# A sliding-window attention loop with interleaved conditioning tiles: the order of its units on three engines

## The chip, the cores and the metric

The kernel runs on one core of a Trainium2 chip. The metric is device time in microseconds (us), the median of several runs. The engines are named as the profile names them: PE is TensorE (PEld its weight loads), DVE is VectorE, ACT is ScalarE, POOL is GpSimd, and SP is the engine whose queue issues all DMA transfers. Each engine takes its own list of instructions in the written order and waits on semaphores that the other engines raise.

## The reference

The kernel computes one layer of a decoder trunk for a prompt of 1,024 tokens and eight single-token samples, all in 32-bit floats. Two head groups run side by side (RWKV-7 time mixing, and attention over a window of 128 keys with a sink per head), then an output projection and a gated feed-forward part with a causal convolution. Shift, scale and gate of both halves come from a conditioning vector. What this document is about is the attention of the prompt, and the conditioning product that is computed beside it:

```python
def _sink_attention(q, k, v, qpos, kpos, sinks):
    s = jnp.einsum('...qkgd,...skd->...kgqs', q, k, ...) * ATTN_SCALE
    ...
    s = jnp.where(valid[..., None, None, :, :], s, MASK_VALUE)
    m = jnp.maximum(jnp.max(s, axis=-1, keepdims=True), sink)
    e = jnp.exp(s - m)
    prob = e / (jnp.sum(e, axis=-1, keepdims=True) + jnp.exp(sink - m))
    return jnp.einsum('...kgqs,...skd->...qkgd', prob.astype(v.dtype), v)

mod = jax.nn.silu(c) @ P['w_ada'] + P['b_ada']      # 1024 -> 6 * 1024, for 9 rows of c
sh1, sc1, g1, sh2, sc2, g2 = jnp.split(mod[:, None, :], 6, axis=-1)
```

The prompt is cut into 8 blocks of 128 queries. A block sees its own 128 keys and the 128 before it (the first block only its own). There are 8 query heads in 2 groups of 4, and each group shares one key and value head.

## The kernel before

The kernel is one program of hand-ordered lists, one for each engine. The attention loop runs over the 8 query blocks (NT = 8, index i) after the input projection and before the chunked RWKV part. One block is two **units**, 2i and 2i + 1, one for each key head; a unit is 4 heads by 128 queries by 256 keys (128 keys in block 0).

The steps, by name and line, are these.

- PE: `scores(i)` (L751) makes the scores of both units of a block, 16 products into PSUM banks 0 to 3, once `mask_max` of both units of the block before has read these banks (semaphore `masked`). `turn_probs(u)` (L764) transposes a unit's probabilities into banks 4 and 5, once `normalise(u)` has written them and `move` has emptied the banks. `values(i)` (L777) makes the products with the values of both units into bank 6, once both units are moved. `ada_tiles(i)` (L932, products on L692) makes one row of the conditioning product, 512 columns for 9 rows of c, into bank 7 out of four weight tiles of 512 KB that SP loads; it waits until VectorE has taken the row before out of that bank (`mod_added`). `ada_turn(g)` (L696, products on L700) turns that row so that features lie on partitions, once ScalarE has copied it.
- ACT: `exps(u)` (L1388) makes the exponentials of a unit in four instructions and one for the sinks. `move(u)` (L1397) copies a unit's turned probabilities out of PSUM. `ada_out(g)` (L1333) copies the conditioning row out of bank 7 for `ada_turn`. `mixed_out(i)` (L1407) copies the attention output out of bank 6 (semaphore `mixed`).
- DVE: `mask_max(u)` (L2164) scales and masks a unit's scores into SBUF (L2172, which raises `masked`), takes the largest (L2174) and makes three small operations. `normalise(u)` (L2180) adds the sink to the sum, takes the reciprocal and scales the unit (L2184 to L2186). `modulation` (L2084, L2088) adds the bias to the turned conditioning row.

Each unit has one of four buffers S4 in turn. Into some iterations the tables called `FIRST` (L930, L1526, L2306) put pieces of the RWKV part that follows. On PE they are decay in iteration 1, rate in 2, norm in 3 and bonus in 5; there the piece comes first, waits for `mixed` of the block before because it writes banks 4 to 6, then come the conditioning tiles, and only after ScalarE or VectorE has taken the piece come the units. On ACT the pieces stand at the head of the iteration (sigmoids of decay and rate, the floor) or, marked 2, at its end, behind `mixed_out` (square and k_rate in iteration 2, a logarithm in 3, root and expr in 4, exps in 5). On DVE they stand at the end of the iteration: scan, kf (waits for k_rate), rkk, kk (waits for root), alpha, kappa and beta, ends for iterations 1 to 7; bonus stands at the head of iteration 5.

The order before, in iteration i:

- PE: `scores(i + 1)`; `ada_turn` of the row of iteration i - 1; `turn_probs(2i)` and `ada_tiles(i)` (with a piece: piece, `ada_tiles(i)`, `turn_probs(2i)`); `turn_probs(2i + 1)`; `values(i)`.
- ACT: `move(2i)`, `move(2i + 1)`, `exps(2i + 2)`, `exps(2i + 3)`, `ada_out`, `mixed_out(i)`.
- DVE: `modulation` of the row of iteration i - 1; `normalise(2i)`, `normalise(2i + 1)`, `mask_max(2i + 2)`, `mask_max(2i + 3)`, pieces.

After the loop PE turns the last row, and the attention of the samples begins: key transposes (L965), a copy on ScalarE, and the scores of the samples (L974), which wait for `mixed` of all blocks and for the last `modulation`. Then the RWKV part starts.

Of the kernel before, what the change touches and what calls it, by code (L numbers as in the profile page):

```python
# [43 lines left out]
NT = T // P  # L44
# [35 lines left out]
def build_program(nc, io):  # L80
    ctx = ExitStack()
    with ctx:
# [316 lines left out]
        ADA_A, ADA_B = 16, 32  # L399
# [285 lines left out]
        def _(pe):  # L685
# [10 lines left out]
            def ada_turn(g, bank, at):  # L696

                pe.wait_ge(s("ada_row"), g + 1)
                for i in range(4):
                    mm = nc.tensor.matmul(ps[:, bank, at + i * 9:at + i * 9 + 9], ada_row[:, i * P:(i + 1) * P],  # L700
                                          const("pick9"), start=True, stop=True)
                mm.then_inc(s("ada_turned"), 1)
# [48 lines left out]
            def scores(i):  # L751
                lo = P if i == 0 else 0
                if i >= 1:
                    pe.wait_ge(s("masked"), 2 * i)
                for j in range(4):
                    for kv in range(2):
                        h = slice(HD * kv, HD * kv + HD)
                        mm = nc.tensor.matmul(ps[:, 2 * kv + j // 2, (j % 2) * 2 * P + lo:(j % 2 + 1) * 2 * P],
                                              PT[h, 14 + j, PO + i * P:PO + (i + 1) * P],
                                              PT[h, 18, PO + (i - 1) * P + lo:PO + (i + 1) * P], start=True, stop=True)  # L760
                        if j == 3:
                            mm.then_inc(s("scored"), 1)

            def turn_probs(u):  # L764
                i = u // 2
                pe.wait_ge(s("probs"), u + 1)
                if u >= 1:
                    pe.wait_ge(s("probs_turned"), u)
                for j in range(4):
                    for kt in range(2):  # L770
                        if i == 0 and kt == 0:
                            continue
                        mm = nc.tensor.transpose(ps[:, 4 + j // 2, ((j % 2) * 2 + kt) * P:((j % 2) * 2 + kt + 1) * P],  # L773
                                                 S4[:, u % 4, j, kt * P:(kt + 1) * P], ident)
                mm.then_inc(s("probs_turns"), 1)

            def values(i):  # L777
                pe.wait_ge(s("probs_turned"), 2 * i + 2)
                if i >= 1:
                    pe.wait_ge(s("mixed"), i)  # L780
                else:
                    pe.wait_ge(s("kvrow_ready"), 1)
                kts = (1,) if i == 0 else (0, 1)
                for j in range(4):
                    for kt in kts:
                        for kv in range(2):
                            mm = nc.tensor.matmul(ps[HD * kv:HD * kv + HD, 6, j * P:(j + 1) * P],
                                                  VA[:, i - 1 + kt, HD * kv:HD * kv + HD], PR[:, kv, j, kt, :],
                                                  start=(kt == kts[0]), stop=(kt == 1))
                mm.then_inc(s("valued"), 1)  # L790
# [146 lines left out]

            pe.wait_ge(mod_ready, 1)
            scores(0)
            for i in range(NT):  # L940
                if i + 1 < NT:
                    scores(i + 1)
                g = ADA_A // 4 + i
                if i >= 1:
                    ada_turn(g - 1, 7, 0)
                if i in FIRST:
                    piece, taken = FIRST[i]
                    pe.wait_ge(s("probs_turned"), 2 * i)
                    pe.wait_ge(s("mixed"), i)
                    piece_of(piece, 0, 0)  # L950
                    ada_tiles(i)
                    pe.wait_ge(*nth(taken, 1))
                    turn_probs(2 * i)
                else:
                    turn_probs(2 * i)
                    ada_tiles(i)
                turn_probs(2 * i + 1)
                values(i)
            ada_turn((ADA_A + ADA_B) // 4 - 1, 7, 0)
            def sample_attention(n):  # L960

                if n == 0:
# [352 lines left out]
        def _(act):  # L1315
# [17 lines left out]
            def ada_out(g, bank):  # L1333
                act.wait_ge(ada_used, 4 * (g + 1))
                if g >= 1:
                    act.wait_ge(s("ada_turned"), g)
                nc.scalar.activation(ada_row[:], ps[:, bank, :], ACT.Copy).then_inc(s("ada_row"), 1)
# [50 lines left out]
            def exps(u):  # L1388
                i = u // 2
                lo = P if i == 0 else 0  # L1390
                act.wait_ge(s("maxed"), u + 1)
                for j in range(4):
                    nc.scalar.activation(S4[:, u % 4, j, lo:], S4[:, u % 4, j, lo:], ACT.Exp, bias=nm[:, u % 4, j:j + 1],  # L1393
                                         accum_out=den[:, u % 4, j:j + 1])
                nc.scalar.activation(sk[:, u % 4, :], sk[:, u % 4, :], ACT.Exp).then_inc(s("exped"), 1)

            def move(u):  # L1397
                i = u // 2
                act.wait_ge(s("probs_turns"), u + 1)
                if u >= 2:  # L1400
                    act.wait_ge(s("valued"), i)
                kt = slice(1, 2) if i == 0 else slice(0, 2)
                nc.scalar.activation(PR[:, u % 2, :, kt, :],
                                     ps[:, 4:6, :].rearrange("p b (j k c) -> p (b j) k c", k=2, c=P)[:, :, kt, :],
                                     ACT.Copy).then_inc(s("probs_turned"), 1)
# [130 lines left out]
            for i in range(NT):  # L1536
                first(i, 1)
                move(2 * i)
                move(2 * i + 1)
                if i + 1 < NT:  # L1540
                    exps(2 * i + 2)
                    exps(2 * i + 3)
                ada_out(ADA_A // 4 + i, 7)
                mixed_out(i)
                first(i, 2)

# [513 lines left out]
        def _(dve):  # L2060
# [103 lines left out]
            def mask_max(u):  # L2164
                i, kv, v, b = u // 2, u % 2, u % 4, u % 2
                lo = P if i == 0 else 0
                dve.wait_ge(s("scored"), u + 1)
                if u >= 4:
                    dve.wait_ge(s("probs_turns"), u - 3)
                win = const("window")[:, lo:].unsqueeze(1).broadcast_to([P, 4, 2 * P - lo])  # L2170
                sc = ps[:, 2 * b:2 * b + 2, :].rearrange("p b (j k) -> p (b j) k", j=2)[:, :, lo:]
                nc.vector.scalar_tensor_tensor(S4[:, v, :, lo:], sc, SCALE, win, ALU.mult, ALU.add).then_inc(s("masked"), 1)  # L2172
                dve.wait_ge(s("masked"), u + 1)
                link(nc.vector.tensor_reduce(mx[:, v], S4[:, v, :, lo:], AX.X, ALU.max))  # L2174
                a = PARAM_AT["sinks"][0] + 4 * kv
                link(nc.vector.tensor_tensor(mx[:, v], mx[:, v], par[:, a:a + 4], ALU.max))
                link(nc.vector.tensor_tensor(sk[:, v], par[:, a:a + 4], mx[:, v], ALU.subtract))
                nc.vector.tensor_scalar(nm[:, v], mx[:, v], -1.0, None, ALU.mult).then_inc(s("maxed"), 1)

            def normalise(u):  # L2180
                i, v = u // 2, u % 4
                lo = P if i == 0 else 0
                dve.wait_ge(s("exped"), u + 1)
                link(nc.vector.tensor_tensor(den[:, v], den[:, v], sk[:, v], ALU.add))  # L2184
                link(nc.vector.reciprocal(rd[:, v], den[:, v]))
                nc.vector.tensor_tensor(S4[:, v, :, lo:], S4[:, v, :, lo:],  # L2186
                                        rd[:, v].unsqueeze(2).broadcast_to([P, 4, 2 * P - lo]),
                                        ALU.mult).then_inc(s("probs"), 1)
# [121 lines left out]
            for i in range(NT):  # L2310
                if i >= 1:
                    modulation(ADA_A + 4 * i - 4, 4, 7).then_inc(s("mod_added"), 1)
                if i == 5:
                    piece_of("bonus", 0, 0)
                normalise(2 * i)
                normalise(2 * i + 1)
                if i + 1 < NT:
                    mask_max(2 * i + 2)
                    mask_max(2 * i + 3)
                for piece in FIRST.get(i, []):  # L2320
                    piece_of(piece, 0, 0)
# [529 lines left out]
```

## Time and profile before

| | |
|---|---|
| median of 3 runs | 1526.52 us (1525.4 to 1528.94) |
| the profiled execution's own time | 1524.38 us |
| its span, first to last instruction | 1522.6 us |
| mean granted TensorE clock over the span | 0.962 |
| busy share of the span | PE 91%, PEld 84%, DVE 60%, ACT 39%, POOL 19% |
| the attention loop, from the first `normalise` to the sample scores | 296.17 to 415.64 us, 119.47 us |

A busy share is an average over stages. In the stretch of the attention loop the profile's slices show PE, DVE and ACT busy in part, one after the other, and no engine full. In the rows below times are us from the span's start; a duration behind the name of a tile is the mean of one instruction in ns, where a row says so. PEclk 1.00 is the level of 2.4 GHz and 0.50 that of 1.2 GHz; a stretch between the two has some of each.

### The profile page before, as it was taken

Reading aid. Unit: us, or ns where it says so; the run is one execution under the profiler, and the core shown is the slowest. Engines: PE = TensorE matmul, PEld = TensorE weight load, DVE = VectorE, ACT = ScalarE, POOL = GpSimd, SP = SyncE. Lnnn points to the kernel's source line nnn. Section 1 sums busy time; section 2 is a strip of 40 time slices with the busy share of each in tenths; the row PEclk is TensorE's granted clock in tenths of the full one; section 3 lists DMA queues with packets and bytes.
Section 4 is the critical chain, followed back from the end, with each engine's and each line's share of the span. In section 5 each row is a group of like instructions: output and inputs, shape, how many; then the busy total and the mean of one; then the engine's idle time right before and its main releaser. Section 6 shows DMA issues by size and latency. Waiting matters only on the chain.

```text
span 1522.6 us, 28088 instructions
## 1 busy us (share of the span) xinstructions
PE 1380.8 (91%) x12232; PEld 1284.5 (84%) x12232; DVE 912.9 (60%) x1201; ACT 594.5 (39%) x814; POOL 291.3 (19%) x296
## 2 busy tenths in 40 slices
PE   4799999777678988889978999999999999999996
PEld 1699999644467877579867999999999999999996
DVE  2743323457557777752479877777877766343455
ACT  3312212275455453421255444433444434333332
POOL 0000000000022201302415332333333310020123
PEclk7899999899889999999999999999999999999998
DMA  9332111234100002013221311222212237745361
GB/s 344 135 98 70 56 42 50 87 146 161 61 3 3 5 4 68 30 70 126 79 89 47 116 61 66 84 83 84 83 57 70 84 117 254 279 163 175 118 221 68
DMA packets 60345, 150.62 MB, mean 99 GB/s; under 512 B 7144, under 2 KB 29176, under 8 KB 59312
## 3 DMA queue, kind: packets, MB, share of 16 engines
q1 hardware_dynamic: 60224, 148.84, 28.0%
q8 instruction: 96, 1.57, 0.4%
q14 instruction: 25, 0.20, 0.0%
HBM read 124.19 MB, written 23.02 MB: 97 GB/s over the span
## 4 chain that ended last, share of the span: by engine, by line
PE 75%; DVE 14%; ACT 6%; DMA 3%; issue 2%; SPq 1%; DVEq 0%; ACTq 0%
PE ps L711 17%; PE ps L1301 16%; PE ps L1222 16%; PE ps L1232 9%; PE ps L816 4%; DMA raw<-ada 2%; PE ps L1156 2%; PE ps L1125 1%; PE ps L692 1%; DVE Z L2582 1%; ACT S L1393 1%; PE ps L773 1%; SPq L499 1%; PE ps L700 1%; PE ps L1177 1%
## 5 line engine op out<-in xcount | busy, mean ns | idle before, releaser
L711 PE MATMUL ps<-XS,spl 128*128 128x344 f32 x1872 | 296.9, 321 | 7.4 <-DVE XS L2112 7.4
L711 PEld LDWEIGHTS ps<-XS,spl 128*128 128x128 f32 x1872 | 295.6, 189 | 8.2 <-issue 7.1
L1301 PE MATMUL ps<-XS,OPS 128*128 128x344 f32 x1056 | 169.0, 320 | 0.1
L1301 PEld LDWEIGHTS ps<-XS,OPS 128*128 128x128 f32 x1056 | 166.7, 188 | 0.8 <-DVE XS L2642 0.4
L1222 PE MATMUL ps<-XT,OPS 128*128 128x344 f32 x960 | 160.6, 319 | 0.2 <-DVE OPS L2609 0.2
L1232 PE MATMUL ps<-XS,OPS 128*128 128x344 f32 x960 | 158.4, 320 | 0.0
L1232 PEld LDWEIGHTS ps<-XS,OPS 128*128 128x128 f32 x960 | 153.2, 188 | 0.0
L1222 PEld LDWEIGHTS ps<-XT,OPS 128*128 128x128 f32 x960 | 152.5, 188 | 0.5 <-DVE OPS L2609 0.5
L1222 PE MATMUL ps<-XS,OPS 128*128 128x344 f32 x720 | 122.0, 323 | 5.1 <-DVE OPS L2609 5.1
L2105 DVE TENSOR_TENSOR spl<-raw,spl 128x1024 fp32r<-128x1024 f32 x26 | 31.8, 1226 | 154.7 <-ACT spl L1352 154.7
L1222 PEld LDWEIGHTS ps<-XS,OPS 128*128 128x128 f32 x720 | 116.3, 190 | 5.3 <-DVE OPS L2609 5.3
L2582 DVE SCALAR_TENSOR_TENSOR Z<-U,par,Z 128x1023 f32<-128x1023 f32 x88 | 116.3, 1322 | 4.2 <-ACT Z L1765 1.7
L1352 ACT ACTIVATE spl<-raw 128x1024 fp32r<-128x1024 f32 x26 | 27.5, 1061 | 204.2 <-PE ps L711 194.4
L1301 PE MATMUL ps<-XT,OPS 128*128 128x344 f32 x528 | 85.2, 320 | 0.0
L1301 PEld LDWEIGHTS ps<-XT,OPS 128*128 128x128 f32 x528 | 83.7, 188 | 0.0
L2613 DVE TENSOR_TENSOR U<-ps,u 128x344 f32<-128x344 f32 x60 | 30.7, 514 | 71.7 <-PE ps L1222 71.0
L2635 DVE TENSOR_TENSOR OPS<-WR,OPS 128x1024 fp32r<-128x1024 f32 x22 | 27.4, 1246 | 73.8 <-ACT OPS L1846 73.8
L1156 PE MATMUL ps<-XS,spl 128*128 128x344 f32 x288 | 53.0, 335 | 7.2 <-DVE XS L2518 7.1
L2609 DVE TENSOR_TENSOR OPS<-TS,OPS 128x1024 fp32r<-128x1024 f32 x40 | 57.9, 1447 | 2.3
L692 PE MATMUL ps<-raw,cTs 128*32 128x512 f32 x192 | 36.4, 720 | 25.0 <-DMA raw<-ada 24.2
L1156 PEld LDWEIGHTS ps<-XS,spl 128*128 128x128 f32 x288 | 46.3, 192 | 13.6 <-DVE XS L2518 9.3
L1846 ACT ACTIVATE OPS<-WR 128x1024 fp32r<-128x1024 f32 x22 | 23.3, 1060 | 84.7 <-PE ps L1301 59.7
(373 smaller groups left out, 2243.6 us busy)
## 6 DMA issues: line engine op xcount, KB each, us to landing
raw<-ada SPq DMA_DIRECT2D x48, 512.0 KB, 5.1
raw<-up SPq DMA_DIRECT2D x34, 512.0 KB, 4.4
g_dram<-Z SPq DMA_DIRECT2D x22, 516.0 KB, 6.0
WR<-down SPq DMA_DIRECT2D x22, 512.0 KB, 5.0
WR<-down SPq DMA_DIRECT2D x11, 1024.0 KB, 4.8
raw<-w_in SPq DMA_DIRECT2D x20, 512.0 KB, 3.4
XF<-g_dram SPq DMA_DIRECT2D x28, 344.0 KB, 5.8
GR<-g_dram SPq DMA_DIRECT2D x16, 344.0 KB, 4.5
```

The source lines that it names most:

```text
L692: mm = nc.tensor.matmul(ps[strip, bank, :], cTs[:, k, :], raw[:, n % 4, x * 512:(x + 1) * 512], start=(k < 4), stop=(k >= 4))
L711: mm = nc.tensor.matmul(ps[:, 3 * bank_set + t, 0:SL], w[:, a, k * P:(k + 1) * P], x[:, k, b, t * SL:(t + 1) * SL], start=(k == order[0] a ...
L816: mm = nc.tensor.matmul(ps[HEADS[g ^ (crossed and c % 2)], bank_of(c), at:at + w], stationary(HEADS[g], c), m, start=True, stop=True)
L1156: mm = nc.tensor.matmul(ps[:, bank, 0:SL], w[:, a, k * P:(k + 1) * P], XS[:, k, b, THIRDS[t]], start=(k == 0 and n == 0), stop=(k == KD - ...
L1222: mm = nc.tensor.matmul(ps[:, product_bank(n, name), 0:SL], OPS[:, slot, a, at:at + P], x[:, k, b], start=(k == 0 and term == 0), stop=(k ...
L1232: mm = nc.tensor.matmul(ps[:, product_bank(n, name), 0:SL], OPS[:, slot, a, k * P:(k + 1) * P], XS[:, k, b, THIRDS[2]], start=(k == 0 and ...
L1301: mm = nc.tensor.matmul(ps[:, BANKS[x], 0:SL], w, v, start=(p == 0 and f == 0 and term == 0), stop=(p == PAIRS - 1 and f == 1 and term == 2))
L1352: nc.scalar.activation(spl[:, slot2, 0], raw[:, slot4], ACT.Copy).then_inc(w_hi, 1)
L2105: return nc.vector.tensor_tensor(spl[:, slot2, 1], raw[:, slot4], spl[:, slot2, 0].bitcast(F32), ALU.subtract)
L2582: link(nc.vector.scalar_tensor_tensor(z[:, d:T], u[:, 0:T - d], col(a, chunk), z[:, d:T], ALU.mult, ALU.add))
L2609: nc.vector.tensor_tensor(OPS[:, slot, 1], src, OPS[:, slot, 0].bitcast(F32), ALU.subtract).then_inc(s("w7_lo"), 1)
L2613: nc.vector.tensor_tensor(dst, ps[:, product_bank(n, name), 0:SL], x[:], ALU.add).then_inc(s("block_sum"), 1)
```

## The change

On PE the scores of block 1 are made ahead of the loop, so that the scores run two blocks ahead of the values, and inside an iteration `scores(i + 2)` stand behind the conditioning turn and ahead of `values(i)`. The conditioning row of iteration i is turned in iteration i itself, behind `turn_probs(2i + 1)`, and no longer in iteration i + 1. On ACT the row is copied behind the first `move`, and the two units alternate: move, row, exponentials, move, exponentials. On DVE the two units alternate too: normalise, mask, normalise, mask. No instruction is added or removed, no size and no buffer changes, and SP's list and POOL's list are untouched.

```diff
@@ PE @@
             pe.wait_ge(mod_ready, 1)
             scores(0)
+            scores(1)
             for i in range(NT):
-                if i + 1 < NT:
-                    scores(i + 1)
-                g = ADA_A // 4 + i
-                if i >= 1:
-                    ada_turn(g - 1, 7, 0)
                 if i in FIRST:
                     piece, taken = FIRST[i]
                     pe.wait_ge(s("probs_turned"), 2 * i)
...
                     turn_probs(2 * i)
                     ada_tiles(i)
                 turn_probs(2 * i + 1)
+                ada_turn(ADA_A // 4 + i, 7, 0)
+                if i + 2 < NT:
+                    scores(i + 2)
                 values(i)
-            ada_turn((ADA_A + ADA_B) // 4 - 1, 7, 0)
+
             def sample_attention(n):
@@ ACT @@
             for i in range(NT):
                 first(i, 1)
                 move(2 * i)
+                ada_out(ADA_A // 4 + i, 7)
+                if i + 1 < NT:
+                    exps(2 * i + 2)
                 move(2 * i + 1)
                 if i + 1 < NT:
-                    exps(2 * i + 2)
                     exps(2 * i + 3)
-                ada_out(ADA_A // 4 + i, 7)
                 mixed_out(i)
                 first(i, 2)
@@ DVE @@
                 normalise(2 * i)
+                if i + 1 < NT:
+                    mask_max(2 * i + 2)
                 normalise(2 * i + 1)
                 if i + 1 < NT:
-                    mask_max(2 * i + 2)
                     mask_max(2 * i + 3)
                 for piece in FIRST.get(i, []):
                     piece_of(piece, 0, 0)
```

## Rows read from the trace of the kernel before

**Rows 1.** Windows, one per iteration: us; PE, PEld, DVE, ACT, POOL busy; PEclk, DMA, GB/s.

```profile
296.17:309.61 13.44, 10.13 (x79) 6.80 (x76) 7.87 (x18) 9.54 (x32) 0.00 (x0) 0.88 0.72 241
309.61:326.22 16.61, 13.57 (x95) 8.29 (x96) 11.05 (x20) 10.32 (x26) 0.00 (x0) 0.84 0.35 126
326.22:342.77 16.55, 12.65 (x100) 8.15 (x99) 9.98 (x19) 12.52 (x28) 0.00 (x0) 1.00 0.35 128
342.77:355.90 13.13, 10.53 (x88) 7.83 (x88) 10.04 (x19) 8.91 (x24) 0.00 (x0) 0.87 0.44 161
355.90:372.93 17.03, 12.62 (x102) 7.86 (x106) 12.43 (x22) 9.39 (x25) 0.98 (x6) 0.90 0.35 124
372.93:387.99 15.06, 9.01 (x88) 6.48 (x80) 11.56 (x20) 8.41 (x24) 1.64 (x1) 0.95 0.39 139
387.99:402.42 14.43, 8.84 (x72) 5.72 (x72) 11.21 (x21) 7.14 (x22) 0.00 (x0) 0.81 0.41 147
402.42:415.64 13.22, 9.32 (x80) 6.42 (x80) 4.36 (x9) 4.16 (x5) 0.00 (x0) 0.87 0.01 2
```

**Rows 2.** The chain that ended last, through iteration 6: start us, us, what.

```profile
389.67 1.97 PE ps L773 x8
391.64 2.82 PE ps L692 x16
394.47 1.04 PE ps L773 x8
395.53 1.02 ACT PR L1403
...
400.68 0.49 ACT ada_row L1337
...
401.21 1.07 PE ps L700 x8
```

**Rows 3.** Waits of DVE in the loop: us in total, times, longest us.

```profile
DVE mod L2088 <- PE ps L700: 25.0, 6, 6.9
DVE F_first L2214 <- ACT F_first L1449: 6.2, 1, 6.2
...
DVE PT L2224 <- ACT PT L1463: 4.2, 1, 4.2
```

**Rows 4.** Waits of the DMA queue of SP in the loop: us in total, times, longest us.

```profile
SPq L499 <- PE ps L692: 79.9, 7, 17.5
```

**Rows 5.** Timeline of DVE in iteration 6: start us, us, line, tiles.

```profile
389.53 0.16 DVE L2184 TENSOR_TENSOR den<-den,sk 128x4 f32<-128x4 f32 x1
...
391.08 1.22 DVE L2172 SCALAR_TENSOR_TENSOR S<-ps,cst 128x1024 f32<-128x1024 f32 x1
...
394.06 1.23 DVE L2172 SCALAR_TENSOR_TENSOR S<-ps,cst 128x1024 f32<-128x1024 f32 x1
...
397.06 1.22 DVE L2241 TENSOR_TENSOR KB<-F_first,EB 128x1024 f32<-128x1024 f32 x1
```

**Rows 6.** Timeline of PE in the loop: start us, us, line, tiles, idle before.

```profile
295.00 3.46 PE L758 MATMUL ps<-PT 64*128 64x256 f32 x16 [2.69 <-DVE S L2172]
...
326.00 2.00 PE L835 MATMUL ps<-PT,lora 64*128 64x344 f32 x6
327.93 1.92 PE L692 MATMUL ps<-raw,cTs 128*32 128x512 f32 x16
...
334.26 1.97 PE L787 MATMUL ps<-PR,VA 128*64 128x128 f32 x32 [1.11 <-ACT PR L1403]
336.16 2.00 PE L758 MATMUL ps<-PT 64*128 64x256 f32 x16
```

**Rows 7.** Timeline of all engines: a piece on ACT, and POOL beside DVE.

```profile
340.24 1.25 ACT L1449 ACTIVATE F_first<-F,sc_mod,par 128x1032 f32<-128x1032 f32 x1
...
372.64 1.93 POOL L1930 TENSOR_TENSOR UNI<-cst,UNI 128x1024 f32<-128x1024 f32 x1
372.93 1.66 DVE L2184 TENSOR_TENSOR den<-den,sk 128x4 f32<-128x4 f32 x1
```

## The prediction

> **What bounds the kernel now.** The first view is the windows, one stretch per iteration of the loop, from its first normalise to that of the next [rows 1]. The reader is to see that the eight stretches sum to 119.47 us, and that in none of them is an engine full: DVE is busy for 8 to 12.4 us of 13 to 17, ACT for 7 to 12.5, PE for 9 to 13.6. That is one thing waiting for another in turn. The second view, the chain that ended last, shows which [rows 2]. In iteration 6 it goes from a turn of probabilities on PE (389.67) over the conditioning tiles, the second turn and a move on ACT (395.53) to the exponentials of both units (from 396.55 to 400.68, so 2.07 each), the copy of the conditioning row (0.49), its turn on PE (1.07), and then DVE's modulation, behind which the next normalise stands. The third view, the waits, counts the last link: DVE stood 25.0 us in six iterations before modulation, waiting for PE's turn of the row [rows 3]. So normalise, which needs nothing of the conditioning row, starts late because modulation stands ahead of it in DVE's list, and the row was copied behind all exponentials. The loop has only this chain to shorten; the part after it takes its input from it, so what the loop gains moves everything behind it.
>
> SP's queue waited for the conditioning products of PE 79.9 us in all [rows 4]: it is ahead of PE, and the loads are not the bound.
>
> **The change, part by part.** I lay the new order out with durations from rows.
>
> *Steps.* On DVE a normalise takes 1.55 (389.53 to 391.08) and a mask_max 2.98 (391.08 to 394.06) [rows 5], so two units take 9.06, and modulation some 0.1. With the pieces an iteration in which DVE never waits lasts its busy time plus some 0.4 of gaps: 11.21 + 0.4 = 11.6 for iteration 6 [rows 1], and by steps 9.06 + 0.1 + two pieces of 1.22 = 11.6 [rows 5]. On PE at 2.4 GHz a piece takes 1.93 and the tiles 1.9, values 1.9, scores 2.0 [rows 6], a turn of probabilities 1.04 and a turn of the row 1.07 [rows 2]. On ACT a move takes 1.02, exps 2.07, the row 0.49 [rows 2]; mixed_out copies as much as the row, 0.49 as an estimate. Each handing over between engines costs up to 0.05 (the row's copy ends at 401.17, its turn starts at 401.21 [rows 2]).
>
> *The turn of the row.* It moves from behind all exponentials to behind the second turn of probabilities. The row is copied after the first move, while PE still turns the second unit, so PE should not wait for it, and the modulation of the next iteration finds it done. The 25.0 us of waits go. What then waits is the next question, iteration by iteration.
>
> *Iteration 0.* The units are half as wide. DVE's work of 7.87 [rows 1] with gaps makes 8.2; its first mask waits for the scores of block 1, which run at 1.2 GHz and last until 298.46 (295.00 + 3.46) [rows 6] while the half normalise ends at 297.2. So 8.2 + 1.2 = 9.4, where it was 13.44.
>
> *Iterations 1 and 2.* Here the pieces tie a chain that the change does not cut. A piece waits for mixed of the block before; behind it come tiles, turn, move (the second turn needs the banks empty), turn, row turn, scores, values, mixed_out. By the steps 1.93 + 1.9 + 1.04 + 1.02 + 1.04 + 1.07 + 2.0 + 1.9 + 0.49 + 0.3 = 12.7 from mixed to mixed. The row turn and the scores now stand ahead of the values, so 3 us of this is the change's own price. Mixed of block 0 comes 2.5 after the first normalise of iteration 1 (exps 2.07 and mixed_out 0.49 behind the last mask). Two rounds end at 27.9; then ACT makes square and k_rate (the latter 1.25 [rows 7], both 2.2), then DVE kf, 1.2 as the other full-width operation [rows 5]. So 31.3 for the two iterations, against 16.61 + 16.55 = 33.16 [rows 1]. DVE's list is strict in order, and its wait for k_rate was 6.2 [rows 3]; DVE now comes to kf at 11.5 (iteration 1, 11.05 + 0.4) + 9.2 = 20.7 and k_rate ends at 30.1, so it should be some 9, with the normalise of iteration 3 queued behind it.
>
> *Iteration 3.* DVE is never held: 10.04 + 0.4 = 10.5, where it was 13.13.
>
> *Iteration 4.* kk at the end of DVE's list waits for root, and that for mixed of this block. The second normalise ends at 1.55 + 2.98 + 1.55 = 6.1, for mask_max now stands between the two; then turn, row turn, scores, values, mixed_out, root (1.0, as a move), kk (2 x 1.25), modulation, bonus (1.2): 6.1 + 1.04 + 1.07 + 2.0 + 1.9 + 0.49 + 1.0 + 2.5 + 0.1 + 1.2 + 0.2 = 17.6. It was 17.03: a loss of 0.6, and the wait for root stays above 4 [rows 3].
>
> *Iterations 5 and 6.* DVE is never held: 11.56 + 0.4 = 12.0 and 11.6, where they were 15.06 and 14.43. In the first of them is a small addition of DVE (sum and sink) that took 1.66 beside a POOL operation of 1.93, which began 0.3 earlier [rows 7]; such an addition takes 0.16 elsewhere [rows 5]. Both orders put kk, which starts POOL, just ahead of this normalise, so I leave the 1.5 in. The Trainium skill (SBUF — State Buffer, "Who interferes with whom") says that DVE and GpSimd share a port pair that whoever issues first holds for a whole instruction, so that issue order decides who is stopped; by that rule DVE would go free if it came first, and the sum would be 1.5 less. The row agrees as to the stop; the order here keeps POOL first.
>
> *Iteration 7 to the sample scores.* Normalise 1.55, turn, tiles, turn, move, values, then the key transposes (as wide as a turn), their copy (as a move): 1.55 + 1.04 + 1.9 + 1.04 + 1.02 + 1.9 + 1.04 + 1.02 + 0.2 = 10.7. The row turn, which stood between values and key transposes, is now under the move. It was 13.22.
>
> The sum is 9.4 + 31.3 + 10.5 + 17.6 + 12.0 + 11.6 + 10.7 = 103.1, against 119.47: 16.4 less, if PE stood at 2.4 GHz after iteration 0.
>
> *The clock.* It didn't before. In seven of the eight stretches PEclk is 0.81 to 0.95 [rows 1]; at 1.2 GHz a turn took 1.97 and not 1.04, and the tiles 2.82 and not 1.9 [rows 2, 6], so one such stretch costs 1.9 on the chain. Busy time by (1 - PEclk) over the rows gives some 9.4 us of PE time lost. The slow scores at 295.00 stood behind a wait of 2.69 [rows 6], and the new order has such places too: before the second turn PE waits some 1.7 for mask_max and normalise, and in iterations 3, 5 and 7 some 3. What goes is the pause ahead of the row turn. Bounds: nothing lost beyond iteration 0 (PE full, the gain 16.4), or as much as before, 9.4, all on the chain (gain 7). I take two or three stretches on the chain, 4.4, because DVE, which the clock does not touch, sets four of the iterations. The gain is then 12.0.
>
> The profiled execution took 1524.38 around a span of 1522.6, so it would take 1512.4. It stands 2.1 below the median shown, which the gain is taken from: 1526.5 - 12.0 = 1514.5.
>
> **The rivals.** *The late values eat more than I count.* Every value product now waits behind scores(i + 2), and those behind the last mask of the iteration. Where mixed is what the next iteration waits for (1, 2, 4), each further us costs directly. For it speaks that DVE's waits for k_rate and root, 6.2 and 4.2 [rows 3], grow in my layout; against it, that the old order laid out from the same steps comes out right: for iteration 3 modulation, two normalise, two mask_max, exps, row and row turn are 0.1 + 3.1 + 5.96 + 2.07 + 0.49 + 1.07 + 0.2 = 13.0, where the row has 13.13 [rows 1]. With 2 us more in each of the four places, and the clock as before, 12 shrinks to 3 to 7: 1519.5 to 1523.5.
>
> *The loop isn't shorter by anything measurable.* The waits move from modulation to kf, kk and the values, and the clock takes the rest: within 3 us, 1523.5 to 1529.5. Against it speak iterations 0, 3, 5 and 6, in which nothing but DVE's own work remains, 12 us together.
>
> *Slower, by the clock.* If PE, with its work cut into shorter groups, got 1.2 GHz for most of the loop, its work would set the time. Over the rows PE's busy time by PEclk is 77 us of work at 2.4 GHz. If two thirds of what PE loses lies on the chain (an estimate between iteration 6, where both slow steps of [rows 2] are on it, and iteration 2, which lost nothing), 16.4 on the chain needs a loss of 25, a mean PEclk of 77 / 102 = 0.76, and slower by 3 needs 29, or 0.73. Below that it decides; at 0.65 the time is 1534. The lowest stretch before is 0.81, and the loop gets denser, which speaks against it.
>
> *Faster than forecast.* PE stays at 2.4 GHz behind iteration 0: 1526.5 - 16.4 = 1510, a little less with DVE ahead of POOL.
>
> **How the numbers follow.** The forecast, a gain of 7 to 16, gets 0.74 with its two ends; late values 0.12; no change 0.07; slower 0.07. Some 0.2%, 3 us, is what a measurement of this kernel can tell from no change. So faster is 0.86, same 0.07, slower 0.07. The range reaches from 16.4 and a run spread of 2 (1508) to the middle of the late values (1521.5).
>
> **What would show it.** In the windows the loop should last 105 to 110 us, with iterations 3, 5 and 6 at 10.5 to 12.5 and DVE without waits in them; modulation's waits for PE should go from 25 to under 5; DVE's wait for k_rate should grow to about 9 and kk's stay at 4 to 5; iterations 1 and 2 together should gain only some 2 us, and iteration 4 nothing. PEclk should be between 0.8 and 0.95. The prediction is wrong if PE waits for the copied row, if scores(i + 2) hold the values for longer than their own 2 us, if the conditioning loads come late (a DMA would then end PE's wait at the tiles), or if the RWKV part after the loop gives time back.

## The result, and the profile after

The changed kernel takes 1509.43 us (median of 3 runs, 1504.39 to 1510.93) against 1526.52: ratio 0.9877, 95% interval 0.9852 to 0.9902. The difference of the medians is 17.1 us, where 12.0 was forecast; the ratio times the median of before is 1507.7, 0.3 under the low end of the range, while the median itself lies inside it. The profiled execution took 1504.39 us around a span of 1502.6, so it is the shortest of the three, and its span is 20.0 under that of before.

The first view to read is again the windows, one stretch per iteration (columns as in [rows 1]), of the changed kernel:

```profile
296.50:306.22 9.72, 8.02 (x60) 5.19 (x58) 7.76 (x19) 5.58 (x21) 0.00 (x0) 0.87 0.76 244
306.22:317.56 11.34, 8.81 (x72) 5.66 (x72) 10.93 (x20) 10.02 (x25) 0.00 (x0) 1.00 0.54 190
317.56:338.97 21.41, 17.32 (x144) 11.92 (x142) 9.98 (x20) 16.73 (x39) 0.00 (x0) 0.92 0.36 137
338.97:349.32 10.35, 7.10 (x52) 4.95 (x54) 9.94 (x20) 6.74 (x18) 0.00 (x0) 0.88 0.57 204
349.32:366.58 17.26, 14.75 (x146) 10.08 (x146) 12.40 (x21) 11.66 (x31) 0.98 (x6) 0.97 0.35 122
366.58:378.45 11.87, 6.14 (x40) 4.92 (x33) 11.46 (x21) 5.83 (x17) 1.65 (x1) 0.68 0.50 177
378.45:391.37 12.92, 11.03 (x116) 8.24 (x114) 11.18 (x21) 8.71 (x27) 0.00 (x0) 0.90 0.33 116
391.37:402.23 10.86, 8.16 (x88) 5.82 (x84) 4.36 (x9) 5.32 (x9) 0.00 (x0) 1.00 0.15 60
```

The eight stretches sum to 105.73 us, 13.7 under the 119.47 of [rows 1]. In iterations 3 and 5 DVE is now busy for 9.94 of 10.35 and 11.46 of 11.87: nothing holds it there. Iteration 2 is the one that grew, from 16.55 to 21.41, and DVE is busy for less than half of it. The waits of DVE in the loop say why (us in total, times, longest us):

```profile
DVE F_first L2214 <- ACT F_first L1448: 11.0, 1, 11.0
DVE PT L2224 <- ACT PT L1462: 4.4, 1, 4.4
DVE S L2172 <- PE ps L758: 2.8, 2, 1.6
DVE mod L2088 <- PE ps L700: 2.2, 1, 2.2
```

The 25.0 us in which modulation waited for the turned row [rows 3] are 2.2. The wait of kf (F_first) for k_rate, 6.2 before, is 11.0. DVE's timeline at the end of iteration 2 shows what is queued behind it:

```profile
326.53 0.17 DVE L2178 TENSOR_SCALAR nm<-mx 128x4 f32<-128x4 f32 x1
337.71 1.23 DVE L2214 TENSOR_TENSOR F_first<-F_first,PT 128x1032 f32<-128x1032 f32 x1 [11.02 <-ACT F_first L1448]
338.86 0.19 DVE L2088 TENSOR_TENSOR mod<-ps,par 128x36 f32<-128x36 f32 x1
338.97 0.15 DVE L2184 TENSOR_TENSOR den<-den,sk 128x4 f32<-128x4 f32 x1
```

DVE stands from 326.7 to 337.71, and the normalise of iteration 3 (338.97), which needs nothing of kf, starts behind it. It is the pattern that the change removed from modulation, one place further on. ACT's timeline shows what k_rate waited for:

```profile
334.90 0.60 ACT L1408 ACTIVATE PT<-ps 128x512 f32<-128x512 f32 x1 [2.01 <-PE ps L787]
335.40 1.15 ACT L1445 ACTIVATE PT<-PT,par 128x1032 f32<-128x1032 f32 x1
336.44 1.24 ACT L1448 ACTIVATE F_first<-F,sc_mod,par 128x1032 f32<-128x1032 f32 x1
```

mixed_out ends at 335.5 behind the values, then come square and k_rate. SP's queue still stands ahead of PE: it waited 71.1 us for the conditioning products in this stretch, as [rows 4] had 79.9. The row's copy on ACT, `ada_out`, stands nowhere among PE's waits.

The windows of the part behind the loop, from the sample scores to the end (columns as above), are the second thing to read. The changed kernel:

```profile
402.23:1502.60 1100.37, 1033.83 (x9968) 984.27 (x9968) 715.83 (x919) 452.09 (x551) 286.95 (x282) 0.98 0.27 94
```

Before:

```profile
415.64:1522.60 1106.96, 1037.23 (x9968) 987.81 (x9968) 716.46 (x919) 452.71 (x551) 286.95 (x282) 0.98 0.27 93
```

So the 20.0 us between the two profiles are 13.7 of the loop and 6.6 behind it, where the diff touches nothing, less 0.3 ahead of it. The loop came as forecast, and a gain that nobody had forecast came on top. The experiments ask whether the change brought that too.

### The profile page after: what moved, and what is told of

The parts are those of the page before. It is cut to its first block, busy times and chain, and to the rows that moved or that the text cites. A ratio compares the mean times of both kernels' runs of the same rounds, so it can differ in the third digit from the quotient of the medians.

```text
span 1502.6 us, 28088 instructions
## 1 busy us (share of the span) xinstructions
PE 1372.8 (91%) x12232; PEld 1280.4 (85%) x12232; DVE 911.8 (61%) x1201; ACT 594.0 (40%) x814; POOL 291.3 (19%) x296
## 4 chain that ended last, share of the span: by engine, by line
PE 78%; DVE 13%; ACT 4%; issue 2%; DMA 2%; SPq 1%; DVEq 0%; ACTq 0%
PE ps L1221 18%; PE ps L711 18%; PE ps L1300 17%; PE ps L1231 10%; PE ps L816 4%; DMA raw<-ada 2%; PE ps L1155 2%; PE ps L1124 1%; PE ps L758 1%; PE ps L692 1%; PE ps L773 1%; DVE S L2172 1%; DVE mx L2174 1%; PE ps L1176 1%; PE ps L787 1%
## 5 line engine op out<-in xcount | busy, mean ns | idle before, releaser
L711 PEld LDWEIGHTS ps<-XS,spl 128*128 128x128 f32 x1872 | 295.9, 189 | 7.9 <-issue 7.1
L1812 ACT ACTIVATE Z<-Z 128x1032 f32<-128x1032 f32 x22 | 23.5, 1069 | 82.3 <-DVE Z L2586 82.3
```

The source lines that it names most:

```text
L711: mm = nc.tensor.matmul(ps[:, 3 * bank_set + t, 0:SL], w[:, a, k * P:(k + 1) * P], x[:, k, b, t * SL:(t + 1) * SL], start=(k == order[0] a ...
```

## The experiments

Four theories. **A**: the turn of the row in its own iteration carries the gain, because it takes a wait from ahead of normalise in DVE's strict list. **B**: the alternating units and the early scores carry it, or are needed for it. **C**: the part behind the loop varies by several us from run to run, the same in all kernels, with where TensorE stands at 1.2 GHz. **D**: the new order makes that part shorter. "Loop" is always from the first normalise of a profile to its sample scores, "behind" from there to the end of the span.

| kernel | median us (lowest to highest, runs) | ratio to before, 95% interval | loop us | behind us |
|---|---|---|---|---|
| changed, first | 1509.43 (1504.39 to 1510.93, 3) | 0.9877, 0.9852 to 0.9902 | 105.73 | 1100.37 |
| row_only | 1514.41 (1513.12 to 1514.88, 5) | 0.9913, 0.9894 to 0.9932 | 107.07 | 1109.09 |
| units_only | 1526.99 (1524.35 to 1533.36, 12) | 1.0006, 0.9991 to 1.002 | 119.5 | 1107.7 |
| scores_only | 1533.38 (1526.88 to 1535.58, 8) | 1.0045, 1.0029 to 1.0061 | 121.29 | 1108.0 |
| after_again | 1514.05 (1511.45 to 1518.21, 5) | 0.9913, 0.989 to 0.9936 | 108.59 | 1109.41 |
| kf_later | 1507.87 (1506.82 to 1513.64, 5) | 0.987, 0.9849 to 0.9891 | 102.04 | 1112.74 |
| after_third | 1508.47 (1507.58 to 1510.2, 5) | 0.9875, 0.9854 to 0.9897 | 107.48 | 1106.30 |
| delay | 1517.9 (1516.42 to 1519.82, 6) | 0.9939, 0.9919 to 0.9959 | 115.19 | 1105.41 |
| before_again | 1528.27 (1522.73 to 1534.73, 12) | 1.0004, 0.9985 to 1.0022 | 121.74 | 1107.93 |
| kf_later_again | 1505.03 (1504.07 to 1508.27, 5) | 0.9868, 0.9843 to 0.9894 | 101.80 | 1105.77 |
| row_kf | 1506.53 (1498.67 to 1510.74, 6) | 0.9867, 0.9837 to 0.9897 | 101.10 | 1107.86 |
| scores_behind | 1520.08 (1516.02 to 1522.42, 10) | 0.9951, 0.9931 to 0.9971 | 114.85 | 1108.29 |
| after_fourth | 1514.51 (1507.67 to 1516.12, 6) | 0.9913, 0.9888 to 0.9939 | 108.63 | 1109.60 |

The kernels from row_only to after_again are one comparison (before: 1526.94), those from kf_later to before_again a second (1527.77), the last four a third (1526.59).

### One part of the change at a time

The row alone, with units and scores in the old order:

```diff
-                if i >= 1:
-                    ada_turn(g - 1, 7, 0)
...
                 turn_probs(2 * i + 1)
+                ada_turn(ADA_A // 4 + i, 7, 0)
                 values(i)
...
                 move(2 * i)
+                ada_out(ADA_A // 4 + i, 7)
                 move(2 * i + 1)
...
-                ada_out(ADA_A // 4 + i, 7)
```

> One part alone: the conditioning row is copied behind the first move and turned in its own iteration; units and scores stay in the old order. Theory A (the cut link is the row: normalise stood behind modulation, which stood behind the row, which stood behind all exponentials): the loop from the first normalise to the sample scores, laid out by the same steps, is 101 us at 2.4 GHz against 100.7 for the whole change, so 103 to 108 measured where the whole change has 105.7, and the time is that of the whole change within 3 us (1507 to 1513). Rival B (the alternation of the units and the scores two blocks ahead carry half of the gain): the loop stays at 110 to 114 and the time at 1516 to 1520.

The alternating units alone, on ACT and DVE:

```diff
                 move(2 * i)
-                move(2 * i + 1)
                 if i + 1 < NT:
                     exps(2 * i + 2)
+                move(2 * i + 1)
...
                 normalise(2 * i)
-                normalise(2 * i + 1)
                 if i + 1 < NT:
                     mask_max(2 * i + 2)
+                normalise(2 * i + 1)
```

> One part alone: the two units alternate on DVE and ACT (normalise, mask, normalise, mask; move, exponentials, move, exponentials); the row and the scores stay in the old order. Theory A: the chain over the exponentials of the second unit, the row and modulation stands as before; laid out by steps the loop is 111 us at 2.4 GHz, as in the old order, so 116 to 121 measured against 119.5, and the time is that of the kernel before within 4 us. Rival B: the loop is some 110 to 114 and the time 5 to 9 us under the kernel before.

The early scores alone, on PE:

```diff
             scores(0)
+            scores(1)
             for i in range(NT):
-                if i + 1 < NT:
-                    scores(i + 1)
...
                 turn_probs(2 * i + 1)
+                if i + 2 < NT:
+                    scores(i + 2)
                 values(i)
```

> One part alone: scores two blocks ahead, scores(i + 2) ahead of values(i), row and units in the old order. Theory A: the scores were never what DVE waited for, so the loop stays at 117 to 122 us and the time at that of the kernel before within 4 us. Rival B: 3 us or more faster.

The row alone gives a loop of 107.07 us and a gain of 12.5 us; the units alone give 119.5 and nothing; the scores alone are 0.45% slower. DVE's waits in row_only and then in units_only, from 288 to 425 us:

```profile
DVE F_first L2211 <- ACT F_first L1446: 7.9, 1, 7.9
...
DVE mod L2085 <- PE ps L700: 5.9, 2, 3.9
DVE den L2181 <- ACT sk L1392: 4.0, 4, 2.1
```

```profile
DVE mod L2089 <- PE ps L700: 25.1, 6, 8.0
DVE F_first L2215 <- ACT F_first L1449: 5.4, 1, 5.4
```

Turning the row early takes modulation's wait from 25.0 to 5.9; alternating the units leaves it at 25.1, and with it the time. A holds and B falls. One bound of A was missed: the 1514.41 us of row_only are 1.4 over the 1507 to 1513 that were taken from the first measurement, but within 0.4 of the changed kernel in the same comparison (1514.05).

That the rest of the change is worth nothing is a sum, though, and not the absence of any effect. These are iterations 1, 2, 4 and 6 of row_only:

```profile
305.92:322.29 16.37, 12.50 (x84) 6.80 (x84) 11.21 (x20) 10.96 (x26) 0.00 (x0) 0.79 0.52 199
322.29:341.15 18.86, 15.90 (x116) 11.12 (x116) 10.09 (x18) 15.78 (x38) 0.00 (x0) 0.91 0.31 113
...
351.52:368.05 16.53, 11.63 (x106) 7.71 (x110) 12.41 (x21) 11.77 (x31) 0.98 (x6) 1.00 0.36 128
...
379.92:391.47 11.55, 9.19 (x94) 6.43 (x90) 11.10 (x21) 9.22 (x30) 0.00 (x0) 0.97 0.45 162
```

In this one profile iterations 1 and 2 last 35.2 us together, where the changed kernel's four profiles have 32.5 on average; iterations 4 and 6 last 16.5 and 11.6, where the changed kernel has 19.3 and 13.0. As far as one profile tells, the alternation and the early scores win in the first two what they lose in the others.

Scores_only keeps modulation's wait too (26.0). Its time missed both expectations: it is 6.4 us over before, where A allowed 4. Why it is slower is not shown. Its loop is 121.29 us, within half a microsecond of the 121.74 of before_again, but that profile is of the fastest of its eight runs (1526.88; the others took 1531.04 to 1535.58). The mean granted clock of its eight runs is 0.956 against 0.960 over the runs of before.

### The changed kernel again, and before again

Nothing is edited in these four.

> The changed kernel once more, for a narrower interval and a second profile. In its first profile the loop took 105.7 us (13.7 less than before) but the part behind it 1100.4 against 1107.0. Theory C (what is gained behind the loop comes and goes from run to run with the places at which PE stands at 1.2 GHz): the loop is again 105 to 107, while the part behind it lies anywhere from 1100 to 1107. Rival D (the change shortens what follows): the part behind the loop is again 1100 to 1101. The ratio should come to 0.987 to 0.991 by C, 0.985 to 0.988 by D.

> The changed kernel once more, nothing edited. Theory C (the part behind the loop lasts 1100 to 1110 us by itself, the same in both kernels, with where TensorE stands at 1.2 GHz): the median comes to 1510 to 1515 us, ratio 0.990 to 0.993, the loop to 105 to 109 us and the part behind it to anything from 1100 to 1110. Theory D (the new order makes the part behind the loop shorter by some 6 us, and the repeat at 1514.05 was the odd one): 1506 to 1510 us, ratio 0.987 to 0.989, with a part behind the loop of 1100 to 1103.

> The changed kernel once more, as the measure of this comparison and for a fourth profile of the part behind the loop. So far its loop was 105.73, 108.59 and 107.48 us and the part behind it 1100.37, 1109.41 and 1106.30, with the TensorE busy for 1033.83, 1039.48 and 1037.53 us there over the same 9,968 products. Theory C: the loop 105 to 109, the time 1505 to 1518, and a part behind the loop that goes with the time that TensorE is busy in it, some 1.5 us for each.

> The kernel before once more, nothing edited, for a second profile of its part behind the loop. Theory C: ratio 1.000 within 0.002, the loop again 119 to 120.5 us, and the part behind it anywhere from 1102 to 1110 us where the first profile had 1107.0. Theory D (the part behind the loop is fixed by the order of the loop): 1107 us again within 1 us.

The first measurement and these three give the change 17.1, 12.9, 19.3 and 12.1 us (medians of each). The loop is nearly fixed, 105.73 to 108.63, mean 107.6; the part behind it is not: 1100.37, 1109.41, 1106.30 and 1109.60, mean 1106.4, against 1106.96 and 1107.93 in the order before. The windows of that part, in after_again, in kf_later and in before_again:

```profile
404.99:1514.40 1109.41, 1039.48 (x9968) 987.77 (x9968) 716.27 (x919) 452.18 (x551) 286.41 (x282) 0.97 0.27 93
```

```profile
399.06:1511.80 1112.74, 1041.86 (x9968) 990.22 (x9968) 716.36 (x919) 452.05 (x551) 285.05 (x282) 0.97 0.27 93
```

```profile
416.67:1524.60 1107.93, 1038.40 (x9968) 989.33 (x9968) 716.53 (x919) 451.99 (x551) 286.84 (x282) 0.97 0.27 93
```

DVE and ACT are busy for the same time in all of them, within 0.7 and 0.2 us, and PE makes the same 9,968 products; but PE is busy for 1033.83 us in the changed kernel's first profile and 1039.48 in its second, at a PEclk of 0.98 and 0.97. So 5.7 of the 9.0 us between these two are the same products taking longer at a lower granted clock; the other 3.4 are not accounted for. The first profile had the shortest part behind the loop of the fourteen, and D, for which it should have come back at 1100 to 1103, fell with the next two (1109.41 and 1106.30). Over all fourteen profiles the ten with the row turned early have 1107.5 us behind the loop on average, and the four without 1107.6.

C holds in that this part varies by several us in one and the same kernel. That it varies alike in all kernels is not shown: the four profiles without the early row lie between 1106.96 and 1108.0. The bounds were not all met either. After_again lies beyond those of both theories, C's by 1.6 us in the loop, 2.4 behind it and 0.0003 in the ratio. The time of after_third, 1508.47, is in D's range (1506 to 1510) and not in C's (1510 to 1515); its part behind the loop is in C's and not in D's. Before_again has a part behind the loop that fits both (D: 1107 within 1), and its loop, 121.74, is 1.2 over C's upper bound. After_fourth met C throughout.

The times show the spread without a profile, though not where in the kernel it arises. Of the 63 runs of before in these comparisons the shortest, 1520.77, had a mean granted clock of 0.964, and the longest four, 1533.75 to 1535.12, had 0.954 or 0.955; over all 63 the clock and the time have a correlation of -0.89, and 0.001 of the clock goes with 1.2 us. The 19 runs of the changed kernel go from 1504.39 (0.966) to 1518.21 (0.959). The three later comparisons ran on three chips, and what a chip adds was not tried; the medians of before on them differ by 1.2 us, while the six runs of after_fourth, on one chip, are 8.5 apart.

### Is a microsecond in the loop a microsecond at the end?

The row maximum of both units of the last block is made four times instead of once:

```diff
-                link(nc.vector.tensor_reduce(mx[:, v], S4[:, v, :, lo:], AX.X, ALU.max))
+                for _ in range(4 if u >= 14 else 1):
+                    link(nc.vector.tensor_reduce(mx[:, v], S4[:, v, :, lo:], AX.X, ALU.max))
```

> The changed kernel with VectorE's row maximum of the two units of the last block made four times instead of once: six more reductions of 1.22 us with their waits, about 7.5 us in iteration 6 ahead of the last normalise steps; the output stays the same. If what the loop loses or gains moves everything behind it (theory A with C), the time is the changed kernel's plus 7.5 us, within 2.5 us, and iteration 6 lasts 19 to 21 us instead of 12.9. If the loop's end is hidden behind something else (rival: the weight loads or the first pieces of the part behind it set its start), it costs less than 4 us.

DVE's timeline in iteration 6 shows four reductions in a row, and the window of that iteration its length:

```profile
381.03 4.99 DVE L2175 TENSOR_REDUCE mx<-S 128x4 f32<-128x1024 f32 x4
```

```profile
376.93:397.29 20.36, 13.46 (x120) 10.27 (x116) 18.49 (x26) 9.70 (x30) 0.00 (x0) 0.75 0.30 104
```

Both bounds of the expectation were met: the iteration grew from 12.9 or 13.1 to 20.36, the loop to 115.19, 7.7 over after_third, and the time by 9.4. The step from loop to end stands: nothing behind the loop hides it. The spans of the two profiles differ by 7.3, and the 1.7 that the medians have over 7.7 lie within the spread of the runs (2.6 us in after_third, 3.4 in delay).

### The wait that is now the longest

kf goes from the end of iteration 2 to the end of iteration 3, ahead of rkk, which needs it:

```diff
-            FIRST = {1: ["scan"], 2: ["kf"], 3: ["rkk"], 4: ["kk"], ...
+            FIRST = {1: ["scan"], 3: ["kf", "rkk"], 4: ["kk"], ...
```

> The changed kernel with one piece of VectorE moved: kf, which waits for ScalarE's k_rate (11.0 us in the changed kernel, with the whole of the next iteration queued behind it), goes from the end of iteration 2 to the end of iteration 3, ahead of rkk that needs it. If that wait is a cost of VectorE's order alone (theory A: the strict list of VectorE sets the loop), iterations 1 to 3 lose some 4 us together (by the same steps as in the prediction: iteration 2 falls from 19 to 13.6 us less what the chain of mixed keeps, iteration 3 grows by the 1.2 of kf), the loop lasts about 101 to 104 us instead of 105.7 to 108.6, and the time lies 3 to 5 us under the changed kernel's of the same comparison, so at a ratio of about 0.988 to before. If the chain from mixed to mixed on TensorE and ScalarE sets these iterations in any case (rival), the wait comes back at the next piece or normalise and the loop is shorter by less than 1.5 us, the time the same as the changed kernel's within 2 us.

> The changed kernel with kf at the end of iteration 3 instead of 2, once more. Its first profile had a loop of 102.04 us, 4 to 6 under the changed kernel's, and a part behind the loop of 1112.74, the longest of all, and its time was the changed kernel's within a microsecond. If that was the placing of TensorE's 1.2 GHz stretches in one comparison (theory C), the loop is again 101 to 103.5 us and the time this time 3 to 6 us under the changed kernel's of the same comparison. If the shorter loop is given back behind it whatever the run (rival), the time is the changed kernel's within 2 us and the part behind the loop is again over 1109.

The windows of iterations 2 and 3 in kf_later_again:

```profile
316.68:330.77 14.09, 12.14 (x98) 8.28 (x98) 9.01 (x18) 10.74 (x26) 0.00 (x0) 0.90 0.38 131
330.77:344.34 13.57, 10.53 (x98) 7.30 (x96) 11.36 (x20) 10.43 (x26) 0.00 (x0) 1.00 0.45 161
```

They were 21.41 and 10.35. The loop is 102.04 and 101.80, 5.7 under the changed kernel's mean, and k_rate no longer appears among DVE's waits: theory A's price, 4 us, was a little small. Part of the wait came back at modulation, which waited 8.7 and 6.6 us in the loop where the changed kernel's profiles have 2.2 to 3.2. The time was 0.6 us under the changed kernel's in one comparison and 9.5 in the other; the expectations, 3 to 5 and 3 to 6, missed both. The average, 5.0, is about what the loop gained, and the first of the two had the longest part behind the loop of all, 1112.74. Over its ten runs this kernel has a median of 1507.2, the changed kernel over its eleven of the same two comparisons 1510.2.

Is the alternation of the units needed for that? The same move of kf in row_only:

> The conditioning row turned in its own iteration, units and scores in the old order, and kf at the end of iteration 3 instead of 2. The row alone gave a loop of 107.07 us with a wait of 7.9 us for k_rate in iteration 2. If what counts is only which waits stand ahead of normalise in VectorE's list (theory A), it comes to the loop of the changed kernel with kf later, 101 to 104 us, and to its time within 3 us. If the alternating units and the early scores are needed once that wait is gone (theory B), its loop stays at 105 us or more.

The loop is 101.10 us and the median 1506.53. A holds again: with these two waits moved, the order of the units is worth nothing that these runs tell.

### Scores behind the values

```diff
                 ada_turn(ADA_A // 4 + i, 7, 0)
+                values(i)
                 if i + 2 < NT:
                     scores(i + 2)
-                values(i)
```

> The changed kernel with the scores of block i + 2 behind the values of block i instead of ahead of them. By the steps of the prediction the chain from mixed to mixed in iterations 1 and 2 and the way to root in iteration 4 lose the 2.0 us of the scores, but the scores then come later for the masks: the loop 104 to 108 us, within 2 us of the changed kernel's, and the time the same within 3 us. If the late values are what the change costs (the prediction's rival of late values), iterations 1 and 2 together fall from 32.8 to 30 us or less, iteration 4 from 17.3 to 15.3, and the time by 4 us or more. VectorE's wait for k_rate tells: 11.0 us in the changed kernel, 7 or less by the rival.

Both expectations missed: the loop is 114.85 us, 6 to 9 longer than the changed kernel's, and the median 5.6 longer than after_fourth's. The wait for k_rate did fall, to 7.8. The windows of iterations 1, 6 and 7:

```profile
305.01:318.24 13.23, 10.53 (x74) 7.29 (x74) 11.02 (x19) 11.52 (x28) 0.00 (x0) 0.89 0.61 230
...
381.50:397.36 15.86, 14.04 (x112) 11.28 (x110) 11.18 (x20) 9.51 (x29) 0.00 (x0) 0.72 0.38 134
397.36:410.31 12.95, 10.54 (x89) 6.86 (x85) 4.37 (x9) 4.86 (x6) 0.00 (x0) 0.77 0.01 2
```

PE's timeline and DVE's at the start of iteration 6 show the new wait:

```profile
380.76 3.68 PE L787 MATMUL ps<-PR,VA 128*64 128x128 f32 x32
384.37 2.95 PE L758 MATMUL ps<-PT 64*128 64x256 f32 x16
```

```profile
381.90 1.23 DVE L2186 TENSOR_TENSOR S<-S,rd 128x1024 f32<-128x1024 f32 x1
387.36 1.22 DVE L2172 SCALAR_TENSOR_TENSOR S<-ps,cst 128x1024 f32<-128x1024 f32 x1 [4.23 <-PE ps L758]
```

With alternating units a mask stands between the two normalise, so DVE needs the next scores 1.5 us into an iteration. Behind the values, both at 1.2 GHz or on the way from it, they come 4.23 us late, and DVE's waits for scores from 288 to 425 us are 17.3, where the changed kernel's four profiles have 6.5 to 9.4. So the place ahead of the values buys more than its 2.0 us cost. The expectation counted DVE's need for the scores as met; that PE at 2.4 GHz would have met it is argued, not shown.

## Why the prediction was right in the loop and short in the sum

**Each iteration.** Forecast at 2.4 GHz, then the mean of the four profiles of the changed kernel: iteration 0, 9.4 and 9.72; 1 and 2 together, 31.3 and 32.5; 3, 10.5 and 10.35; 4, 17.6 and 19.3; 5, 12.0 and 11.86; 6, 11.6 and 13.04; 7, 10.7 and 10.87. The sum was 103.1 and with 4.4 for the clock 107.5; measured 107.6. That the two meet within 0.1 is partly luck: 4.4 was a choice between 0 and 9.4. The iterations that ran over are 1 and 2 (by 1.2 together), 4 (by 1.7) and 6 (by 1.4), and iteration 6 is one in which the prediction had DVE never held. In 4 and 6 PE's lower level of the clock meets DVE. Iteration 4 lasted 17.26 in the first profile and 19.9 to 20.0 in the others; PE's timeline of after_fourth shows it starting behind slow scores and values:

```profile
348.16 3.79 PE L758 MATMUL ps<-PT 64*128 64x256 f32 x16
351.88 3.12 PE L787 MATMUL ps<-PR,VA 128*64 128x128 f32 x32
```

In iteration 6 DVE's first mask waits 1.30 us for scores that took 3.63 in the first profile, behind a wait of PE:

```profile
374.30 1.97 PE L773 MATMUL ps<-cst,S 128*128 128x128 f32 x8 [3.42 <-DVE S L2186]
376.06 1.71 PE L700 MATMUL ps<-cst,ada_row 128*128 128x9 f32 x8
377.70 3.63 PE L758 MATMUL ps<-PT 64*128 64x256 f32 x16
```

PE idles 3.42 us for normalise and then works at 1.2 GHz (PEclk of the stretch 0.68), in iteration 5, one of those where the prediction said PE would wait some 3.

**The waits.** In the four profiles modulation, under 5: 2.2 to 3.2. k_rate about 9: 9.5 to 11.0. Root 4 to 5: 4.4 to 5.6. PEclk between 0.8 and 0.95 in the loop: 0.87 to 0.91 over the whole of it, though single stretches went from 0.68 to 1.00.

**The signs of being wrong.** PE waited nowhere for the copied row, and ahead of the conditioning tiles it waited for modulation (2.1 us in each of the four profiles) and for no DMA. But one sign came true: scores(i + 2) held the values for longer than their own 2 us. In iterations 3 and 5 of all four profiles they took 3.62 to 3.79, and iterations 4 and 6, which follow, are those that ran over most.

**DVE beside POOL.** The small addition of iteration 5 stayed stopped, by the timeline of all engines:

```profile
366.30 1.94 POOL L1930 TENSOR_TENSOR UNI<-cst,UNI 128x1024 f32<-128x1024 f32 x1
366.58 1.66 DVE L2184 TENSOR_TENSOR den<-den,sk 128x4 f32<-128x4 f32 x1
```

It ends with POOL's operation, at 368.24, as in [rows 7] and as the prediction left it in. The Trainium skill (SBUF — State Buffer, "Who interferes with whom") says that a DVE operation with two inputs in SBUF contends with a GpSimd one that reads SBUF; the row agrees, at 1.66 us where the same addition took 0.15 in the next iteration.

**The rivals.** Late values: the chain through the values is there (iterations 1 and 2 lasted 1.2 longer than laid out), but moving the scores out of their way cost 7 us of loop, so the early scores are the cheaper side of it. No change, and slower by the clock: refuted; PEclk over the loop is 0.87 to 0.91, as before (0.86 and 0.89 in the two profiles). (The 1534 us that the prediction gives for a PEclk of 0.65 come to 1538 by its own two thirds; nothing else there uses the number.) Faster than forecast: its number, 1510, is the one first measured, but not by its mechanism, for PE did not stay at 2.4 GHz behind iteration 0, and what came on top came from behind the loop.

**The step that failed.** It is the last one: "The range reaches from 16.4 and a run spread of 2 (1508)", that is, a gain of at most 18.4, where the ratio gave 18.8. The mechanism and the loop were right, and the delay shows that "what the loop gains moves everything behind it" holds. Mis-sized was the term for what the rest of the kernel does by itself. The prediction names no row for the two us, and the three runs of before already spread over 3.5; 63 runs spread over 14.4 us, and the part behind the loop lasts from 1100.4 to 1112.7 us in fourteen profiles. Against the mean loop of before, 120.6 (119.47 and 121.74; the first, which the sum was made against, is the shorter), the change gains 13.0 in the loop. The medians of the four comparisons average 15.3, and the first one, 17.1, held a profile whose part behind the loop was the shortest of all. Of the 2.3 us between loop and average, the means of the part behind the loop give 1.0 (1107.4 and 1106.4); the rest is not settled, and it is less than what two comparisons of the same kernel differ by.

## What to carry to other kernels

In a strict list a wait is paid by whatever stands behind it: look for the wait that critical work does not need, move that one, and then look at once for the next. Here the turn of the row alone gave all of the gain, the alternation and the early scores round it nothing in sum, and moving one more piece (kf) took another 5.7 us out of the loop. Before a range is given for a short part of a long kernel, look at how far the rest moves by itself: the spread of three runs is not it.

## What the runs showed of the hardware

The time of one and the same kernel went with the mean granted TensorE clock of the run: 0.954 to 0.964 with 1535 to 1521 us before, 0.958 to 0.966 with 1518 to 1504 after. The same products in the same order were at the 1.2 GHz level in different places from one profile to the next: in the part behind the loop, whose instructions no edit touched, PE was busy from 1033.83 to 1041.86 us, and that part was longer by 12.4 us at the one end than at the other. What sets the places within a run was not tried, and that the clock causes the whole of the spread is not shown: the busy time of PE covers 8.0 of the 12.4 us.
